# Feed-forward gate and up: two of a pair's four weight differences formed by GpSimd

## The chip, the cores and the metric

The program runs on one core of a Trainium2 chip. The metric is device time in microseconds (us), from one launch. A core has five engines with a queue of instructions each: TensorE (PE in the profile; its weight loads are PEld), VectorE (DVE), ScalarE (ACT), GpSimd (POOL) and SyncE (SP), which here only issues DMAs. They meet through semaphores.

## What is computed

The reference runs a mixture-of-experts transformer block and then two further layers on 512 tokens of 1024 features in float32. Each of these two layers has two feed-forward blocks (four in the program), and the change touches them alone:

```python
D_FF = 2816
def swiglu(x, w_gate, w_up, w_down):
    return (jax.nn.silu(x @ w_gate) * (x @ w_up)) @ w_down
...
    for layer in range(DEPTH_2):
        f = swiglu(rmsnorm(h, nw[0]), ffn_w_gate[layer, 0], ffn_w_up[layer, 0], ffn_w_down[layer, 0])
        h = h + FFN_RES_SCALE * rmsnorm(f, nw[1])
        ...
        f = swiglu(rmsnorm(h, nw[4]), ffn_w_gate[layer, 1], ffn_w_up[layer, 1], ffn_w_down[layer, 1])
        h = h + FFN_RES_SCALE * rmsnorm(f, nw[5])
```

## The kernel before

`ffn_products` runs once for each feed-forward block. Its 2816 hidden columns are 22 tiles of 128 in 11 pairs. Pair 0 is done plainly; **pairs 1 to 10** use a product scheme with seven block products where a plain 2x2 product has eight (rows of a weight block in two halves, its two column tiles, the tokens in two halves of 256). The blocks are fed to TensorE in the order B11, T1, T2, B21, T3, B22, T4 (the constants of class `Halves`, 0 to 6). The B's are plain quarters of the pair's weights; the T's are differences that have to be formed on chip:

- T1 = second column tile less the first, upper rows, written to a buffer of its own ("spare", tile `f_ffn_mixed`);
- T2 = lower right quarter less T1, over B11's place;
- T3 = lower right quarter less upper right quarter, over the latter's place;
- T4 = lower left quarter less T2, in the spare buffer.

Each quarter holds gate and up together, 128 partitions x 1024 elements, and a pair's quarters lie in `weight_pieces` or in `f_ffn_more`, by turns. `halves.place` and `halves.block` give these places.

Every product is done in three matmuls of parts, so each of the seven blocks is split: ScalarE copies it as the high part (`high`, L3042, rounded to fp32r), then VectorE subtracts that from the block and writes the low part (`low`, L3148, semaphore `w_low`). Both go into one entry of a **ring of 5** entries (`f_ffn_ring`), so each entry is refilled for the block five places on. One block is then 24 matmuls of 256 columns (`slot`).

The order of the work is written out by hand in one block with a queue for each engine. TensorE runs the slots of a pair in order. Ahead of the **last slot of a pair (T4)** it waits for `c22_ok`: VectorE must have added the bank pair of T3's slot to a kept product (L3210), since the T4 slot adds on into these banks. L3210 itself can only start when the fifth slot (T3) is complete, and the B22 slot runs meanwhile. ScalarE and VectorE run one loop over the slots: after slot n of TensorE they evacuate what it left, and then do `high(n + 5)` and `low(n + 5)`. So the next pair's first blocks are made while this pair's later slots run: `low` of B11 comes behind the third slot, `low` of T1 behind the fourth, then L3210 behind the fifth.

The differences stand inside `low` on VectorE (L3130 to L3148): T1 (L3134) ahead of the low part of B11, T2 (L3138) ahead of the low part of T1, T3 (L3140) ahead of the low part of T2, T4 (L3144) ahead of the low part of B21. One semaphore, `t_ok`, counts the four, and `high` on ScalarE waits for it at each T. T1 also waits until the previous pair's T4 has been split (`w_low`), as both use the spare buffer. The weights of a pair arrive by four DMAs from SP (`load`, L2895), issued about a pair's time ahead. GpSimd's queue holds in this block nothing but `seam.pool` (L2740, at the block's end).

```python
                if n + H.RING < entries:
                    low(n + H.RING)
```

Of the kernel before, what the change touches and what calls it, by code (L numbers as in the profile page):

```python
# [2809 lines left out]
def ffn_products(k, name, raw, u, made, w_gate, w_up, w_down, hidden, gain, next_gain, ahead, late, out, keeps):  # L2810
# [4 lines left out]
    nc = k.nc  # L2815
    H = Halves
    pairs = FF_T // 2
# [4 lines left out]
    with Stage(nc, name) as s:  # L2822
# [10 lines left out]
        pair_in, down_in = [s.sem(f"pair_in{n}") for n in range(2)], [s.sem(f"down_in{n}") for n in range(2)]  # L2833
        first_high, first_low, per_first = s.sem("first_high"), s.sem("first_low"), 2 * KD * P // FIRST
        w_high, w_low, gate_mm, up_mm = s.sem("w_high"), s.sem("w_low"), s.sem("gate_mm"), s.sem("up_mm")
        silu_ok, whole_ok = s.sem("silu_ok"), s.sem("whole_ok")
        sum_ok, sum_high, sum_low = s.sem("sum_ok"), s.sem("sum_high"), s.sem("sum_low")
        t_ok, slot_mm = s.sem("t_ok"), s.sem("slot_mm")
        seeded, p5_out, p6_out, c22_ok, c12_ok = (s.sem(n) for n in ("seeded", "p5_out", "p6_out", "c22_ok", "c12_ok"))
        silu_11, silu_12, silu_21 = s.sem("silu_11"), s.sem("silu_12"), s.sem("silu_21")  # L2840
        whole_11, whole_12, whole_21 = s.sem("whole_11"), s.sem("whole_12"), s.sem("whole_21")
# [4 lines left out]
        halves = Halves(u, sums, ring, mixed[:, 0, :], pieces)  # L2846
# [183 lines left out]
        def _(eng):  # L3030
            def high(n):
                i, p = n % H.SLOTS, 1 + n // H.SLOTS
                if i == H.B11:
                    eng.wait_ge(pair_in[p % 2], (p + 1) // 2 * 64)
                if n < 4:
                    eng.wait_ge(up_mm, n // 2 + 1)
                elif n > 4:
                    eng.wait_ge(slot_mm, n - 4)
                if i in (H.T1, H.T2, H.T3, H.T4):
                    eng.wait_ge(t_ok, (p - 1) * 4 + (H.T1, H.T2, H.T3, H.T4).index(i) + 1)  # L3040
                to = halves.entry(n).high.rearrange("p (m n) -> p m n", n=P)
                nc.scalar.activation(to, halves.place(p, i), ACT.Copy).then_inc(w_high, 1)  # L3042

# [83 lines left out]
        def _(v):  # L3127
            def low(n):
                p, i = 1 + n // H.SLOTS, n % H.SLOTS
                if i == H.B11:  # L3130
                    v.wait_ge(pair_in[p % 2], (p + 1) // 2 * 64)
                    if n:
                        v.wait_ge(w_low, 2 + n)
                    nc.vector.tensor_tensor(halves.place(p, H.T1), halves.block(p, 0, 1), halves.block(p, 0, 0), ALU.subtract).then_inc(t_ok, 1)  # L3134
                if i == H.T1:
                    v.wait_ge(t_ok, (p - 1) * 4 + 1)
                    v.wait_ge(w_low, 2 + n)
                    nc.vector.tensor_tensor(halves.place(p, H.T2), halves.block(p, 1, 1), halves.place(p, H.T1), ALU.subtract).then_inc(t_ok, 1)  # L3138
                if i == H.T2:
                    nc.vector.tensor_tensor(halves.place(p, H.T3), halves.block(p, 1, 1), halves.block(p, 0, 1), ALU.subtract).then_inc(t_ok, 1)  # L3140
                if i == H.B21:
                    v.wait_ge(t_ok, (p - 1) * 4 + 2)
                    v.wait_ge(w_low, 1 + n)
                    nc.vector.tensor_tensor(halves.place(p, H.T4), halves.block(p, 1, 0), halves.place(p, H.T2), ALU.subtract).then_inc(t_ok, 1)  # L3144
                v.wait_ge(w_high, 2 + n + 1)
                to = halves.entry(n)
                view = lambda x: x.rearrange("p (m n) -> p m n", n=P)
                nc.vector.tensor_tensor(view(to.low), halves.place(p, i), view(to.high).bitcast(F32), ALU.subtract).then_inc(w_low, 1)  # L3148
# [83 lines left out]

        @block.gpsimd
        def _(pool):
            seam.pool(pool)


# [1291 lines left out]
```

## Time and profile before

| | |
|---|---|
| median of 3 runs | 3355.5 us (3354.59 to 3365.94) |
| the profiled execution | 3354.32 us, its span 3352.5 us |
| busy in the span: PE | 2982.3 us (89%) |
| PEld | 2438.8 us (73%) |
| DVE | 1669.5 us (50%) |
| ACT | 1203.8 us (36%) |
| POOL | 371.4 us (11%) |
| mean granted TensorE clock | 0.955 of full speed |

Busy time is the time in which an engine had an instruction in work; matmuls are pipelined, so several overlap. The shares are of the whole span, which holds very different stages: the four feed-forward blocks start at about 1055, 1830, 2179 and 3010 us. "Idle before" an instruction is its engine's time with nothing in work, and the arrow names what ended it. Successive instructions of VectorE overlap by about 0.1 us in the records: the distance from start to start is a little less than the duration.

### The profile page before, as it was taken

To read this page: it belongs to the slowest core of one execution; us is meant where nothing else is said; L and a number is where in the kernel's file an instruction comes from. 1 tells how busy PE (TensorE), PEld (TensorE's weight loads), DVE (VectorE), ACT (ScalarE), POOL (GpSimd) and SP (SyncE) were. 2 spreads that over 40 slices of the span, in tenths; PEclk is the share of its full clock that TensorE was granted. 3 is DMA by queue.
4 is the path that set the end of the run, shared out by engine and by line. 5 is a ranking of instruction groups with operands and counts; after the bars stand their busy time and mean duration, and the time that the engine had idled before them with its cause. 6 is when DMAs were issued, how large, how long until landed. Compare 5 with 4: busy or idle time off the path is not lost. (4 is left out here: it accounts for less than half of the span.)

```text
span 3352.5 us, 50692 instructions
## 1 busy us (share of the span) xinstructions
PE 2982.3 (89%) x21350; PEld 2438.8 (73%) x21350; DVE 1669.5 (50%) x1988; ACT 1203.8 (36%) x1818; POOL 371.4 (11%) x255
## 2 busy tenths in 40 slices
PE   6997676977775999999878999999999999799999
PEld 4995572332224998787677998799988876689997
DVE  3227642111116883435355884487533457538853
ACT  4116410000005553425324553455434444425532
POOL 2981001000001000100020000100000007200000
PEclk8998888999996999999899999999999999899999
DMA  6533157999984433131004333143312220223322
GB/s 230 184 98 152 42 198 319 427 426 427 426 374 142 126 101 113 51 101 41 1 15 126 102 101 123 41 139 101 125 64 76 88 77 2 82 82 103 126 95 76
DMA packets 221540, 479.66 MB, mean 143 GB/s; under 512 B 17825, under 2 KB 180092, under 8 KB 207758
## 3 DMA queue, kind: packets, MB, share of 16 engines
q1 hardware_dynamic: 214250, 458.96, 37.9%
q0 software_dynamic: 6912, 16.79, 1.3%
q8 instruction: 161, 2.64, 0.3%
q10 hardware_dynamic: 164, 0.84, 0.1%
q14 instruction: 53, 0.43, 0.0%
HBM read 457.65 MB, written 27.28 MB: 145 GB/s over the span
## 5 line engine op out<-in xcount | busy, mean ns | idle before, releaser
L453 PE MATMUL psum_banks<-u_high,f_ffn_ring 128*128 128x256 f32 (+1 forms) x1408 | 406.5, 289 | 0.9 <-DVE f_ffn_ring L3178 0.9
L454 PE MATMUL psum_banks<-u_low,f_ffn_ring 128*128 128x256 f32 (+1 forms) x1408 | 405.6, 288 | 0.0
L455 PE MATMUL psum_banks<-u_high,f_ffn_ring 128*128 128x256 f32 (+1 forms) x1408 | 405.5, 288 | 0.0
L2106 PE MATMUL psum_banks<-expert_ring,experts_x_t 128*64 128x512 f32 x1024 | 232.6, 609 | 65.0 <-DMA expert_ring<-in_expert_w_gate 32.7
L453 PEld LDWEIGHTS psum_banks<-u_high,f_ffn_ring 128*128 128x128 f32 x1408 | 264.6, 188 | 10.1 <-DVE f_ffn_ring L3178 4.3
L455 PEld LDWEIGHTS psum_banks<-u_high,f_ffn_ring 128*128 128x128 f32 x1408 | 265.7, 189 | 5.9
L454 PEld LDWEIGHTS psum_banks<-u_low,f_ffn_ring 128*128 128x128 f32 x1408 | 264.5, 188 | 6.0 <-issue 0.2
L453 PE MATMUL psum_banks<-f_ffn_sums,f_ffn_ring 128*128 128x256 f32 x960 | 266.1, 277 | 0.3 <-issue 0.3
L454 PE MATMUL psum_banks<-f_ffn_sums,f_ffn_ring 128*128 128x256 f32 x960 | 266.0, 277 | 0.0
L455 PE MATMUL psum_banks<-f_ffn_sums,f_ffn_ring 128*128 128x256 f32 x960 | 266.0, 277 | 0.0
L3164 DVE TENSOR_TENSOR f_ffn_ring<-f_ffn_more,f_ffn_ring 128x2048 fp32r<-128x2048 f32 x44 | 100.9, 2293 | 292.5 <-ACT f_ffn_ring L3058 292.5
L2106 PEld LDWEIGHTS psum_banks<-expert_ring,experts_x_t 128*64 128x64 f32 x1024 | 82.5, 140 | 214.0 <-issue 211.3
L3058 ACT ACTIVATE f_ffn_ring<-f_ffn_more 128x2048 fp32r<-128x2048 f32 x44 | 84.3, 1916 | 287.5 <-PE psum_banks L455 287.5
L455 PEld LDWEIGHTS psum_banks<-f_ffn_sums,f_ffn_ring 128*128 128x128 f32 x960 | 181.1, 189 | 0.0
L453 PEld LDWEIGHTS psum_banks<-f_ffn_sums,f_ffn_ring 128*128 128x128 f32 x960 | 180.2, 188 | 0.4 <-issue 0.4
L454 PEld LDWEIGHTS psum_banks<-f_ffn_sums,f_ffn_ring 128*128 128x128 f32 x960 | 180.2, 188 | 0.0
L2189 ACT ACTIVATE experts_silu<-psum_banks 128x512 f32<-128x512 f32 x16 | 9.6, 598 | 441.2 <-PE psum_banks L2106 441.2
L2740 POOL TENSOR_TENSOR weight_pieces<-x_tokens,u_made 128x1024 f32<-128x1024 f32 x12 | 28.7, 2391 | 1177.0 <-DVE x_tokens L2673 1177.0
L453 PE MATMUL psum_banks<-f_ffn_ring 128*128 128x512 f32 x384 | 150.0, 391 | 0.5
L455 PE MATMUL psum_banks<-f_ffn_ring 128*128 128x512 f32 x384 | 149.5, 389 | 0.0
L2167 DVE TENSOR_TENSOR experts_hidden<-experts_silu,psum_banks 128x512 f32<-128x512 f32 x16 | 11.0, 688 | 278.1 <-PE psum_banks L2106 278.1
L454 PE MATMUL psum_banks<-f_ffn_ring 128*128 128x512 f32 x384 | 149.4, 389 | 0.0
(703 smaller groups left out, 7674.0 us busy)
## 6 DMA issues: line engine op xcount, KB each, us to landing
expert_ring<-in_expert_w_gate SPq DMA_DIRECT2D x32, 2048.0 KB, 37.0
expert_ring<-in_expert_w_up SPq DMA_DIRECT2D x30, 2048.0 KB, 37.3
expert_ring<-in_expert_w_down SPq DMA_DIRECT2D x28, 2048.0 KB, 37.2
f_ffn_more<-in_ffn_w_down SPq DMA_DIRECT2D x88, 512.0 KB, 4.3
weight_pieces<-in_ffn_w_gate SPq DMA_DIRECT2D x48, 512.0 KB, 4.9
weight_pieces<-in_ffn_w_up SPq DMA_DIRECT2D x48, 512.0 KB, 6.8
f_ffn_more<-in_ffn_w_gate SPq DMA_DIRECT2D x40, 512.0 KB, 4.9
f_ffn_more<-in_ffn_w_up SPq DMA_DIRECT2D x40, 512.0 KB, 6.9
```

The costliest lines, as they stand in the source:

```text
L453: nc.tensor.matmul(out, lhs.high, rhs.high, start=start, stop=False, skip_group_check=True)
L454: nc.tensor.matmul(out, lhs.high, rhs.low, start=False, stop=False, skip_group_check=True)
L455: return nc.tensor.matmul(out, lhs.low, rhs.high, start=False, stop=stop, skip_group_check=True)
L2106: last = nc.tensor.matmul(k.ps[half, bank, :], self.xt[:, q, half], self.rows_of(n, a, q * HID, HID), start=q == 0, stop=q == KD - 1)
L2167: nc.vector.tensor_tensor(self.hh[:], self.sg[:], k.ps[:, 3, :], ALU.mult).then_inc(self.h_ok, 1)
L2189: nc.scalar.activation(self.sg[:], k.ps[:, 2, :], ACT.Silu).then_inc(self.silu_ok, 1)
L2740: nc.gpsimd.tensor_tensor(self.xn[:, t % 2, :], self.k.x[:, t, :], self.next_gain, ALU.mult).then_inc(self.xg_ok, 1)
L3058: nc.scalar.activation(down_w(b % 2).high, down_raw(b % 2), ACT.Copy).then_inc(d_high, 1)
L3164: nc.vector.tensor_tensor(w.low, down_raw(b % 2), w.high.bitcast(F32), ALU.subtract).then_inc(d_low, 1)
```

## The change

GpSimd gets a loop over the pairs at the start of its queue. For each it forms T1 and, right behind, T3, each with a semaphore of its own (`t1_ok`, `t3_ok`). VectorE keeps T2 and T4, which `t_ok` now counts alone. ScalarE's `high` and VectorE's `low` wait for the matching semaphore.

```diff
+        t1_ok, t3_ok = s.sem("t1_ok"), s.sem("t3_ok")
...
-                if i in (H.T1, H.T2, H.T3, H.T4):
-                    eng.wait_ge(t_ok, (p - 1) * 4 + (H.T1, H.T2, H.T3, H.T4).index(i) + 1)
+                if i == H.T1:
+                    eng.wait_ge(t1_ok, p)
+                if i == H.T3:
+                    eng.wait_ge(t3_ok, p)
+                if i in (H.T2, H.T4):
+                    eng.wait_ge(t_ok, (p - 1) * 2 + (H.T2, H.T4).index(i) + 1)
...
                 if i == H.B11:
                     v.wait_ge(pair_in[p % 2], (p + 1) // 2 * 64)
-                    if n:
-                        v.wait_ge(w_low, 2 + n)
-                    nc.vector.tensor_tensor(halves.place(p, H.T1), halves.block(p, 0, 1), halves.block(p, 0, 0), ALU.subtract).then_inc(t_ok, 1)
                 if i == H.T1:
-                    v.wait_ge(t_ok, (p - 1) * 4 + 1)
+                    v.wait_ge(t1_ok, p)
                     v.wait_ge(w_low, 2 + n)
                     nc.vector.tensor_tensor(halves.place(p, H.T2), halves.block(p, 1, 1), halves.place(p, H.T1), ALU.subtract).then_inc(t_ok, 1)
-                if i == H.T2:
-                    nc.vector.tensor_tensor(halves.place(p, H.T3), halves.block(p, 1, 1), halves.block(p, 0, 1), ALU.subtract).then_inc(t_ok, 1)
                 if i == H.B21:
-                    v.wait_ge(t_ok, (p - 1) * 4 + 2)
+                    v.wait_ge(t_ok, (p - 1) * 2 + 1)
                     v.wait_ge(w_low, 1 + n)
                     nc.vector.tensor_tensor(halves.place(p, H.T4), halves.block(p, 1, 0), halves.place(p, H.T2), ALU.subtract).then_inc(t_ok, 1)
                 v.wait_ge(w_high, 2 + n + 1)
+                if i == H.T3:
+                    v.wait_ge(t3_ok, p)
...
         @block.gpsimd
         def _(pool):
+            for p in range(1, pairs):
+                n = (p - 1) * H.SLOTS
+                pool.wait_ge(pair_in[p % 2], (p + 1) // 2 * 64)
+                if p > 1:
+                    pool.wait_ge(w_low, 2 + n)
+                nc.gpsimd.tensor_tensor(halves.place(p, H.T1), halves.block(p, 0, 1), halves.block(p, 0, 0), ALU.subtract).then_inc(t1_ok, 1)
+                pool.wait_ge(t1_ok, p)
+                nc.gpsimd.tensor_tensor(halves.place(p, H.T3), halves.block(p, 1, 1), halves.block(p, 0, 1), ALU.subtract).then_inc(t3_ok, 1)
             seam.pool(pool)
```

VectorE's queue before, from the low part of one pair's T4 to the middle of the next pair (here the weights of the next pair are in `f_ffn_more`; L3148 is a low part):

```order
L3148 TENSOR_TENSOR f_ffn_ring<-f_ffn_mixed,f_ffn_ring 128x1024
L3134 TENSOR_TENSOR f_ffn_mixed<-f_ffn_more 128x1024
L3148 TENSOR_TENSOR f_ffn_ring<-f_ffn_more,f_ffn_ring 128x1024
L3138 TENSOR_TENSOR f_ffn_more<-f_ffn_more,f_ffn_mixed 128x8x128
L3148 TENSOR_TENSOR f_ffn_ring<-f_ffn_mixed,f_ffn_ring 128x1024
L3210 TENSOR_TENSOR f_ffn_mixed<-f_ffn_mixed,psum_banks 128x2x256
L3212 TENSOR_TENSOR f_hidden<-f_ffn_silu,psum_banks 128x256
L3140 TENSOR_TENSOR f_ffn_more<-f_ffn_more 128x8x128
L3148 TENSOR_TENSOR f_ffn_ring<-f_ffn_more,f_ffn_ring 128x1024
```

The same stretch of VectorE's queue in the changed program (L3150 is now a low part, L3140 is T2, L3212 the former L3210):

```order
L3150 TENSOR_TENSOR f_ffn_ring<-f_ffn_mixed,f_ffn_ring 128x1024
L3150 TENSOR_TENSOR f_ffn_ring<-f_ffn_more,f_ffn_ring 128x1024
L3140 TENSOR_TENSOR f_ffn_more<-f_ffn_more,f_ffn_mixed 128x8x128
L3150 TENSOR_TENSOR f_ffn_ring<-f_ffn_mixed,f_ffn_ring 128x1024
L3212 TENSOR_TENSOR f_ffn_mixed<-f_ffn_mixed,psum_banks 128x2x256
L3214 TENSOR_TENSOR f_hidden<-f_ffn_silu,psum_banks 128x256
L3150 TENSOR_TENSOR f_ffn_ring<-f_ffn_more,f_ffn_ring 128x1024
```

The row L3134 and the row L3140 are gone, so the low part of T4 is followed at once by that of the next B11, and L3212 comes as the fourth row behind the low part of T4, where L3210 was the fifth. GpSimd's queue in the changed program, at the start of the first feed-forward block, where before the branch was followed by L2740 alone:

```order
L3235 UNCONDITIONAL_BRANCH
L3242 TENSOR_TENSOR f_ffn_mixed<-f_ffn_more 128x1024
L3244 TENSOR_TENSOR f_ffn_more<-f_ffn_more 128x8x128
L3242 TENSOR_TENSOR f_ffn_mixed<-weight_pieces 128x1024
L3244 TENSOR_TENSOR weight_pieces<-weight_pieces 128x8x128
```

Ten such couples of T1 (L3242) and T3 (L3244) stand there for each of the four blocks, 80 instructions in all, and nothing but semaphore waits between them.

## Rows read from the trace of the kernel before

**Rows 1.** Windows: one pair, then 190 us of gate and up; (x) counts instructions

```profile
core 0: us, PE busy (x) PEld busy (x) DVE busy (x) ACT busy (x) POOL busy (x), PEclk, DMA share, GB/s
1107.61:1126.64 19.03, 19.03 (x170) 19.03 (x170) 15.62 (x16) 10.06 (x14) 0.00 (x0) 1.00 0.35 111
1072.00:1262.00 190.00, 190.00 (x1641) 188.38 (x1641) 154.84 (x158) 99.82 (x128) 0.00 (x0) 1.00 0.32 102
```

**Rows 2.** Waits of TensorE for VectorE's weights: us in total, times, longest

```profile
PE psum_banks L453 <- DVE f_ffn_ring L3178: 0.9, 3, 0.3
```

**Rows 3.** Timeline, VectorE, one pair's transition: start, us, line, tiles

```profile
1125.31 1.23 DVE L3148 TENSOR_TENSOR f_ffn_ring<-f_ffn_mixed,f_ffn_ring 128x1024 fp32r<-128x1024 f32 x1 [0.60 <-ACT f_ffn_ring L3042]
1126.64 1.23 DVE L3134 TENSOR_TENSOR f_ffn_mixed<-weight_pieces 128x1024 f32<-128x1024 f32 x1
1128.03 1.23 DVE L3148 TENSOR_TENSOR f_ffn_ring<-weight_pieces,f_ffn_ring 128x1024 fp32r<-128x1024 f32 x1 [0.16 <-ACT f_ffn_ring L3042]
1129.37 1.23 DVE L3138 TENSOR_TENSOR weight_pieces<-weight_pieces,f_ffn_mixed 128x1024 f32<-128x1024 f32 x1
1130.54 1.23 DVE L3148 TENSOR_TENSOR f_ffn_ring<-f_ffn_mixed,f_ffn_ring 128x1024 fp32r<-128x1024 f32 x1
1131.89 0.69 DVE L3210 TENSOR_TENSOR f_ffn_mixed<-f_ffn_mixed,psum_banks 128x512 f32<-128x512 f32 x1
```

**Rows 4.** Timeline, TensorE: first product of the pair's last weight block

```profile
1134.41 0.28 PE L453 MATMUL psum_banks<-u_high,f_ffn_ring 128*128 128x256 f32 x1
```

**Rows 5.** Timeline: the first pair's transition, then those of a slower stretch

```profile
1080.20 2.99 ACT L3042 ACTIVATE f_ffn_ring<-f_ffn_more 128x1024 fp32r<-128x1024 f32 x3 [5.00 <-PE psum_banks L455]
...
1080.27 0.69 DVE L3159 TENSOR_TENSOR f_hidden<-f_ffn_mixed,psum_banks 128x512 f32<-128x512 f32 x1 [3.41 <-PE psum_banks L455]
1080.88 1.22 DVE L3140 TENSOR_TENSOR f_ffn_more<-f_ffn_more 128x1024 f32<-128x1024 f32 x1
...
1090.15 1.23 DVE L3134 TENSOR_TENSOR f_ffn_mixed<-weight_pieces 128x1024 f32<-128x1024 f32 x1
...
1096.33 0.28 PE L453 MATMUL psum_banks<-u_high,f_ffn_ring 128*128 128x256 f32 x1
...
2250.87 1.23 DVE L3134 TENSOR_TENSOR f_ffn_mixed<-weight_pieces 128x1024 f32<-128x1024 f32 x1
...
2290.45 1.23 DVE L3134 TENSOR_TENSOR f_ffn_mixed<-weight_pieces 128x1024 f32<-128x1024 f32 x1
...
2298.64 0.28 PE L453 MATMUL psum_banks<-u_high,f_ffn_ring 128*128 128x256 f32 x1
...
2369.59 1.23 DVE L3134 TENSOR_TENSOR f_ffn_mixed<-weight_pieces 128x1024 f32<-128x1024 f32 x1
```

**Rows 6.** GpSimd's tensor operations by line: duration ns min/median/max, first and last start

```profile
L2740 POOL TENSOR_TENSOR weight_pieces<-x_tokens,u_made x12: 2366/2396/2405, 1381.7 to 2527.0; 128x1024 f32<-128x1024 f32 x12
...
L244 POOL TENSOR_TENSOR mix_in_mod_w<-mix_in_mod_w,modulation_act x28: 1885/1896/3950, 70.8 to 209.9; 128x1024 f32<-128x1024 f32 x28
...
L931 POOL TENSOR_TENSOR mix_in_mod_w<-tok,const_rope x4: 1287/1297/1311, 214.4 to 226.8; 128x512 f32<-128x512 f32 x4
```

**Rows 7.** Timeline: two-input operations of GpSimd and VectorE that meet

```profile
65.06 1.90 POOL L242 TENSOR_TENSOR log_gates<-mix_in_mod_w,modulation_act 128x1024 f32<-128x1024 f32 x1 [2.54 <-DMA mix_in_mod_w<-in_w_ada]
66.91 3.94 POOL L242 TENSOR_TENSOR tok<-mix_in_mod_w,modulation_act 128x1024 f32<-128x1024 f32 x1
...
65.69 3.40 DVE L853 TENSOR_TENSOR mix_in_w_low<-w_in_chunk,mix_in_w_high 128x2048 fp32r<-128x2048 f32 x1 [7.46 <-ACT mix_in_w_high L807]
```

**Rows 8.** Timeline: TensorE held by a late weight operation of VectorE

```profile
2546.28 2.29 DVE L853 TENSOR_TENSOR odd_in_w_low<-weight_pieces,odd_in_w_high 128x2048 fp32r<-128x2048 f32 x1 [8.85 <-ACT odd_in_w_high L807]
...
2547.04 0.28 PE L455 MATMUL psum_banks<-odd_in_w_high,u_low 128*128 128x256 f32 x1
2548.62 0.38 PE L453 MATMUL psum_banks<-odd_in_w_high,u_high 128*128 128x256 f32 x1 [1.31 <-DVE odd_in_w_low L853]
2548.84 0.28 PE L454 MATMUL psum_banks<-odd_in_w_low,u_high 128*128 128x256 f32 x1
```

## Prediction

> **What bounds the kernel now.** I read the windows first, since the change lives in the gate and up part of four feed-forward blocks and nowhere else. There TensorE is busy from end to end: 19.03 of 19.03 us in one pair, 190.00 of 190 us over ten pairs, at a granted clock of 1.00, while VectorE is busy 15.62 us of a pair and GpSimd not at all [rows 1]. Then the waits of TensorE: in all four blocks it has waited 0.9 us for VectorE's weights, at their very start [rows 2]. So a microsecond saved on VectorE is worth nothing here as such, and one in which TensorE is held goes straight into the end: the part has no slack on TensorE in which it could be made up. The question is only whether the new arrangement holds TensorE.
>
> The place to look is the transition from one pair to the next, where VectorE has its densest stretch. The timeline shows it [rows 3]: low part of T4 (1125.31), T1 (1126.64), low part of the next B11 (1128.03), T2 (1129.37), low part of T1 (1130.54), then L3210 from 1131.89 to 1132.58. TensorE's last slot of the pair starts at 1134.41 and needs L3210 [rows 4]. So the distance from T1's start to the slot's start is 7.77 us, and VectorE has 1.8 us to spare.
>
> **What the change does, part by part.**
> It takes T1 and T3 from VectorE: 80 operations of 1.23 us (1.22 in the other parity) [rows 3, 5], 98 us of busy time on an engine that TensorE doesn't wait for. Worth: 0. It adds no DMA and moves none; SP's loads hang on the same semaphore as before and each lands long before its pair begins. GpSimd's queue has nothing else in these parts, so nothing stands behind its new waits but L2740 at the block's end, long after the tenth pair.
>
> *The price on GpSimd.* The nearest row is a product of two different full streams of 128x1024 in float32: 2.40 us. The operation with a broadcast factor costs 1.90; a strided one of half the size 1.30, so 2.6 for the whole [rows 6]. T1 and T3 are two full streams read in runs of 128 elements: I take 2.40, and keep 1.90 and 2.60 as ends.
>
> *What happens where the two engines meet.* It is to be seen early in the program [rows 7]. GpSimd's operation ends at 66.96. VectorE's, with both inputs in SBUF, starts in the records at 65.69 and ends at 69.09: 3.40 us, where the same operation alone takes 2.29 [rows 8]. GpSimd's next one is on record from 66.91 and ends at 70.85: 3.94 us for a 1.90 us operation. So the two don't share. The one that came later waits until the other is done, then runs whole, ending its own duration less 0.15 us after the other's end (2.13 against 2.29; 1.76 against 1.90). And a waiting engine comes next: VectorE's operation ended with GpSimd in line, and GpSimd had its turn.
>
> A rule speaks to this. The Trainium skill, "Advanced Engine Details and Errata", section VectorE Performance Modes, says that GpSimd and those VectorE operations block each other that run in a two-port mode, and its table of instructions gives tensor_tensor no such mode; by it nothing would wait, and the change would come out at the time of before. The trace speaks against that reading [rows 7]. "SBUF — State Buffer", section Who interferes with whom, adds the case of a VectorE operation with two SBUF inputs against a GpSimd one that reads SBUF, and by that the sum below stands.
>
> *The chain now.* All operations from the low part of T4 to the low part of T1 have both inputs in SBUF. With GpSimd's T1 released when VectorE's was, at 1126.64:
> - T1 on GpSimd ends at 1126.64 + 2.40 = 1129.04. The low part of B11 is ready at 1128.03, and waits.
> - It ends at 1129.04 + 1.08 (1.23 less 0.15) = 1130.12. Meanwhile GpSimd, released by its own T1, has put T3 in line, ahead of VectorE's T2, which waits for the end of this low part.
> - T3 on GpSimd ends at 1130.12 + 2.25 = 1132.37. T2 has waited.
> - T2 ends at 1132.37 + 1.08 = 1133.45; the low part of T1 1.17 later (as 1131.77 follows 1130.60 before [rows 3]), at 1134.62.
> - L3210 ends 0.60 later (0.69, with the usual overlap of about 0.1), at 1135.22. That is 8.58 us after T1's start.
> - What a release of TensorE costs [rows 8]: VectorE's operation ends at 2548.57, the second matmul starts at 2548.84, where it follows the first by 0.12 in an unbroken stream. So the stream resumes as if it had begun 0.15 after the release: 8.73 us after T1's start.
>
> TensorE wanted the slot after 7.77. **It is held 0.96 us in each ordinary transition.** Behind L3210 VectorE has no T3 to do, so it has caught up by the next transition, and the loss neither grows nor is given back.
>
> *Other transitions* [rows 5]. Nine of a block's ten pairs have a transition ahead of them, 36 in all. The first of each block finds VectorE behind: T1 at 1090.15, the slot at 1096.33, only 6.18 us. There the removed T3 helps: the low part of T2 could start when ScalarE's first copy is done (1080.20 + 1.05, so about 1081.3) and not at 1082.0, and since VectorE then works without a pause, T1 comes 0.7 earlier, at 1089.44. 1089.44 + 8.73 - 1096.33 = 1.84 us held, four times. In the third block TensorE runs slower matmuls for a long stretch (19.79 us a pair, from the T1's at 2250.87 to 2369.59: seven transitions); there the distance is 8.19, and the hold 0.54. Sum: 25 x 0.96 + 7 x 0.54 + 4 x 1.84 = 24.0 + 3.8 + 7.4 = **35 us**.
>
> *Edits that I cost at nothing.* T1 and T3 of a block's first pair run on GpSimd as soon as the weights are in, beside VectorE's sums; they may delay these by up to 4.8 us less the 2.5 they take off. Cover: VectorE idles 3.41 us before 1080.27, waiting for TensorE [rows 5]; without that cover it would cost up to 2 us a block. T3's result is needed two slots after it is ready, and T2's by ScalarE at about 1131.9: it comes at 1133.45, and delays a copy whose slot is three places off.
>
> The profiled execution took 3354.3 us, 1.2 below the median of the runs; 3354.3 + 35.2 = 3389.5. **I predict 3390 us.**
>
> **The rivals.**
> *It just fits (not slower).* The chain holds GpSimd's price twice. At 1.90 us each, as with the broadcast factor, L3210's release would come at 7.73 us, just inside 7.77: ordinary transitions cost nothing, the first ones 0.84 each, and the time is 3354.3 + 3.4 = 3358 us. It decides at a price of 1.92. For it: the rows show that price for this size. Against: all rows with two full streams show 2.37 or more.
> *They don't block each other (not slower).* The two-port rule above, or operands that happen not to meet: T1 and T3 run in the shadow, VectorE gains, TensorE had no gap, 3354 us. Against: the trace [rows 7].
> *More than the hold.* Strided reading at 2.60 us adds 0.4 to each transition, 36 x 0.4 = 14: 3404 us. Or the gaps leave TensorE in the slower matmuls of the third block's stretch: 0.75 us more a pair, less 0.42 us of hold, 25 x 0.33 = 8: 3398 us. For it: that stretch exists and the trace gives no cause. Against: after a 1.3 us gap [rows 8] the matmuls go on 0.12 apart.
> *Faster.* Nothing waits for VectorE that it would release sooner; only if the slower stretch is absent by chance, some 7 us, less than 0.5%.
> That the change doesn't do what it says is out: the order shows the 80 operations on GpSimd, and none of the two kinds on VectorE.
>
> **How the numbers follow.** The forecast has 0.74, more than the hold 0.08, just fits 0.08, no blocking 0.06, faster 0.04. About 0.5% (17 us) is what a measurement of this kernel can tell from no change. Slower by more than that: 0.74 + 0.08 = 0.82, of which a price near 2.1 would take back little; within it: 0.08 + 0.06 = 0.14; faster by more: 0.04. The range: with a price halfway between 1.90 and 2.40, the holds are 0.46, 0.04 and 1.34, 17 us in all, 3371 us; with 2.60 it is 3404. The runs' own spread adds 3 to 4 us each way: 3368 to 3408. Left out are the two cases near 3356 and the faster one, 0.18.
>
> **What would show it.** Right: T1 and T3 on GpSimd, of which T3 lasts about 3.3 us in the records; the low part of B11 about 2.1 us and T2 about 3.2 us instead of 1.23; a wait of TensorE for the former L3210 in nearly every transition, some 35 us over 36; pairs of 20.0 us. Wrong step by step: T1 other than 2.40 shows the price wrong; records of 1.2 us on VectorE the blocking; T2 ahead of T3 the order of turns. The prediction is wrong altogether if TensorE shows no wait for the former L3210 while the other steps hold.

## The result and the profile after

The changed kernel is slower, by about 1%. The runs of it that count took 3393.71, 3394.11 and 3402.33 us (a fourth, of 3583.9 us at a granted clock of 0.819 on average, is left out), the kernel before 3355.54 (median of four). The ratio is 1.0081, its 95% interval 1.0042 to 1.012; the medians of these few runs (3394.1 and 3355.5) lie 38.6 us or 1.15% apart, near its upper end. The profiled execution took 3393.7 us, with a span of 3391.9: 39.4 us more than that of before, where the prediction had 35.2.

The page of the changed kernel, its span, busy times, and the two rows of costly groups on TensorE's first product of a slot:

```profile
span 3391.9 us, 50774 instructions
PE 3008.7 (89%) x21350; PEld 2446.4 (72%) x21350; DVE 1690.6 (50%) x1908; ACT 1203.0 (35%) x1818; POOL 599.1 (18%) x335
...
L453 PE MATMUL psum_banks<-u_high,f_ffn_ring 128*128 128x256 f32 (+1 forms) x1408 | 411.9, 293 | 24.6 <-DVE f_ffn_mixed L3212 23.7
...
L453 PEld LDWEIGHTS psum_banks<-u_high,f_ffn_ring 128*128 128x128 f32 x1408 | 265.0, 188 | 41.4 <-DVE f_ffn_mixed L3212 30.9
```

L3212 is the former L3210, VectorE's sum that TensorE's last slot of a pair needs. The list of TensorE's waits (tile, line, releaser: idle us, times, longest) says the same. The list of the kernel before has no such line for L3210. The 0.9 us of [rows 2] are a different wait, and still there; new is

```profile
PE psum_banks L453 <- DVE f_ffn_mixed L3212: 23.7, 36, 2.6
```

36 times, which is once in each transition. The 23.7 us are TensorE's idle time between the modelled end of one matmul and the start of the next; the delay of the stream is longer. Measured as below, at the second matmul of each slot, the 36 holds come to 33.4 us. The timeline of the pair of [rows 3, 4] shows one. VectorE:

```profile
1125.18 1.23 DVE L3150 TENSOR_TENSOR f_ffn_ring<-f_ffn_mixed,f_ffn_ring 128x1024 fp32r<-128x1024 f32 x1 [0.60 <-ACT f_ffn_ring L3047]
1127.97 2.07 DVE L3150 TENSOR_TENSOR f_ffn_ring<-weight_pieces,f_ffn_ring 128x1024 fp32r<-128x1024 f32 x1 [1.56 <-ACT f_ffn_ring L3047]
1130.14 3.23 DVE L3140 TENSOR_TENSOR weight_pieces<-weight_pieces,f_ffn_mixed 128x1024 f32<-128x1024 f32 x1
1133.30 1.21 DVE L3150 TENSOR_TENSOR f_ffn_ring<-f_ffn_mixed,f_ffn_ring 128x1024 fp32r<-128x1024 f32 x1
1134.43 0.67 DVE L3212 TENSOR_TENSOR f_ffn_mixed<-f_ffn_mixed,psum_banks 128x512 f32<-128x512 f32 x1
```

GpSimd in the same stretch (T1, then T3):

```profile
1126.56 2.40 POOL L3242 TENSOR_TENSOR f_ffn_mixed<-weight_pieces 128x1024 f32<-128x1024 f32 x1 [14.30 <-DVE f_ffn_ring L3150]
1129.04 3.26 POOL L3244 TENSOR_TENSOR weight_pieces<-weight_pieces 128x1024 f32<-128x1024 f32 x1
```

And TensorE:

```profile
1134.06 0.28 PE L454 MATMUL psum_banks<-u_low,f_ffn_ring 128*128 128x256 f32 x1
1134.17 0.28 PE L455 MATMUL psum_banks<-u_high,f_ffn_ring 128*128 128x256 f32 x1
1135.16 0.39 PE L453 MATMUL psum_banks<-u_high,f_ffn_ring 128*128 128x256 f32 x1 [0.71 <-DVE f_ffn_mixed L3212]
1135.39 0.28 PE L454 MATMUL psum_banks<-u_low,f_ffn_ring 128*128 128x256 f32 x1
```

The reader is to see a relay. T1 (1126.56 to 1128.96) makes the low part of B11 last 2.07 us; T3, next in line, starts in the records at 1129.04 but lasts 3.26, to 1132.30; T2 comes up behind it and lasts 3.23; the low part of T1 and L3212, which were 1.2 and 0.7 us as ever, are late behind T2. L3212 ends at 1135.10, 8.54 us after T1's start (predicted 8.58). Unheld, the second matmul of the slot would have started at 1134.40, 0.23 after the last one before the gap by the 0.113 us of this stream; it started at 1135.39: a hold of 0.99 us (predicted 0.96). In the first transition of the first block the second matmul comes at 1095.31, where the unbroken stream would have had it at 1093.44: 1.87 us (predicted 1.84). The first transitions of the other three blocks held TensorE for 1.23, 2.87 and 1.23 us. In the second and fourth block TensorE came up to them at 0.118 us a matmul and not 0.113; in the third T1 started 5.7 us ahead of the slot (6.8 in the first block) and had itself to wait for VectorE (3.24 us).

All durations of T2 and T3, by line (ns: least, median, most), show that nearly every pair goes so:

```profile
L3242 POOL TENSOR_TENSOR f_ffn_mixed<-weight_pieces x20: 2402/2407/3243, 1086.5 to 3233.1; 128x1024 f32<-128x1024 f32 x20
...
L3244 POOL TENSOR_TENSOR weight_pieces<-weight_pieces x20: 3257/3261/3420, 1089.0 to 3235.6; 128x1024 f32<-128x1024 f32 x20
...
L3140 DVE TENSOR_TENSOR weight_pieces<-weight_pieces,f_ffn_mixed x20: 1224/3234/3241, 1090.1 to 3236.7; 128x1024 f32<-128x1024 f32 x20
```

The windows of [rows 1] for ten pairs of each block: TensorE was busy for 190.00 of 190 us, and now (columns: window, length, then busy us and count of PE, PEld, DVE, ACT, POOL, the granted clock, DMA)

```profile
1072.00:1262.00 190.00, 183.91 (x1560) 181.12 (x1559) 151.86 (x133) 94.55 (x122) 51.01 (x18) 1.00 0.32 101
1845.00:2035.00 190.00, 184.84 (x1494) 179.07 (x1493) 155.09 (x135) 95.41 (x121) 51.00 (x18) 1.00 0.35 110
```

VectorE is not lighter: it lost 25 us of operations in a block and its records still fill 152 and 155 us, since time spent in line counts as busy. The granted clock is 1.00 as before.

**Where the 39 us lie.** From VectorE's first gate/up operation of a block to its first down operation, the four blocks took 208.80, 207.92, 214.70 and 207.92 us before, and take 220.69, 218.79, 220.58 and 218.79 now: +11.9, +10.9, +5.9, +10.9, together 39.5. That is as much as the whole span grew by, but in part by chance: the stretches ahead of the first, second and third block changed too, by -4.1, +5.3 and -1.1 us, and cancel. The profiles of all kernels differ so: outside gate and up they took between 2489 and 2501 us by TensorE's records (the kernel before 2492). A pair's period, T1's start to T1's start, was 19.04 us (19.79 in the slower stretch of the third block). Now it has two values, as GpSimd's timeline of the second block shows:

```profile
1875.87 2.40 POOL L3242 TENSOR_TENSOR f_ffn_mixed<-weight_pieces 128x1024 f32<-128x1024 f32 x1 [19.13 <-DVE f_ffn_ring L3150]
...
1895.92 2.40 POOL L3242 TENSOR_TENSOR f_ffn_mixed<-f_ffn_more 128x1024 f32<-128x1024 f32 x1 [14.31 <-DVE f_ffn_ring L3150]
...
1916.26 2.41 POOL L3242 TENSOR_TENSOR f_ffn_mixed<-weight_pieces 128x1024 f32<-128x1024 f32 x1 [14.60 <-DVE f_ffn_ring L3150]
...
1936.32 2.40 POOL L3242 TENSOR_TENSOR f_ffn_mixed<-f_ffn_more 128x1024 f32<-128x1024 f32 x1 [14.30 <-DVE f_ffn_ring L3150]
```

20.05, 20.34, 20.06. The first is 19.04 + 1.00, the second 19.79 + 0.55: the pair in between ran its matmuls at the slower pace, 0.118 us apart where the others are 0.113 apart. Of the 32 ordinary transitions 13 are of the longer kind, three or four in each block.

### The profile page after: what moved, and what is told of

Read it like the earlier page. It is cut to its first block and busy times, and to the rows that moved or that the text cites. A ratio compares the mean times of both kernels' runs of the same rounds, so it can differ in the third digit from the quotient of the medians.

```text
span 3391.9 us, 50774 instructions
## 1 busy us (share of the span) xinstructions
PE 3008.7 (89%) x21350; PEld 2446.4 (72%) x21350; DVE 1690.6 (50%) x1908; ACT 1203.0 (35%) x1818; POOL 599.1 (18%) x335
## 5 line engine op out<-in xcount | busy, mean ns | idle before, releaser
L453 PE MATMUL psum_banks<-u_high,f_ffn_ring 128*128 128x256 f32 (+1 forms) x1408 | 411.9, 293 | 24.6 <-DVE f_ffn_mixed L3212 23.7
L2106 PE MATMUL psum_banks<-expert_ring,experts_x_t 128*64 128x512 f32 x1024 | 243.4, 632 | 53.7 <-DMA expert_ring<-in_expert_w_gate 29.4
L3150 DVE TENSOR_TENSOR f_ffn_ring<-weight_pieces,f_ffn_ring 128x1024 fp32r<-128x1024 f32 x100 | 139.1, 1391 | 65.1 <-ACT f_ffn_ring L3047 63.3
L3150 DVE TENSOR_TENSOR f_ffn_ring<-f_ffn_more,f_ffn_ring 128x1024 fp32r<-128x1024 f32 x100 | 134.6, 1349 | 56.1 <-ACT f_ffn_ring L3047 55.1
```

The lines of the kernel that those rows point to most:

```text
L453: nc.tensor.matmul(out, lhs.high, rhs.high, start=start, stop=False, skip_group_check=True)
L2106: last = nc.tensor.matmul(k.ps[half, bank, :], self.xt[:, q, half], self.rows_of(n, a, q * HID, HID), start=q == 0, stop=q == KD - 1)
```

## The experiments

Of the 12 runs six take the changed kernel apart, two rebuild its loss by other means or repeat it, and four follow a gain that came unasked. In these sessions the kernel before ran at medians of 3368.9 to 3373.7 us, between 3346 and 3386, and not at 3355. It wasn't profiled there; the kernels below that TensorE goes through unheld show blocks at 19.79 us a pair in place of 19.04, up to all four, each worth 7 us, and I take that for the main cause. No run shows it, and the rest of the program varies too. So times are compared within a session, and the periods of the pairs read beside them.

**1. Is VectorE's time worth anything, and which side of GpSimd's work blocks?** The first kernel drops T1 and T3 from both engines; the second keeps GpSimd busy for as long, and writing to the same places, but reading nothing.

```diff
 # e1_no_t1_t3, GpSimd's loop
-                nc.gpsimd.tensor_tensor(halves.place(p, H.T1), ...).then_inc(t1_ok, 1)
-                pool.wait_ge(t1_ok, p)
-                nc.gpsimd.tensor_tensor(halves.place(p, H.T3), ...).then_inc(t3_ok, 1)
+            nc.gpsimd.memset(halves.spare, 0.0).then_inc(t1_ok, 1)
 # e2_write_only: each of the two becomes
+                for m in range(3):
+                    done = nc.gpsimd.memset(halves.place(p, H.T1), 0.0)
```

> This kernel leaves T1 and T3 out: neither engine forms them, GpSimd only fills the spare buffer once per feed-forward block, and VectorE's queue is that of the changed kernel. Theory (the hold comes from the two engines meeting; VectorE's own time is worth nothing in gate and up): TensorE waits nowhere for the former L3210, low parts and T2 last 1.22 us, time 3354 us, within 0.3% of before. Rival (the gate and up part gains from a lighter VectorE, and the change loses more than the whole of its loss elsewhere): clearly under 3340 us. Rival (the loss comes from the new semaphores and waits of VectorE and ScalarE, not from GpSimd's work): still some 3390 us.

> Here GpSimd keeps its place, waits and semaphores, but instead of T1 and T3 it does three fills each of the same destination (writes only, no reads; T1's and T3's values are left out). A fill of this size took 0.95 us before, so T1's signal comes after about 2.9 to 3.0 us, later than the 2.40 us of the real T1. Theory (a read port that both need is held whole): VectorE's operations stay at 1.2 us, T2 starts about 0.3 us later than before, L3212 still in time: no wait of TensorE, 3355 us. Rival (it is the lateness of GpSimd's results that holds the chain, whatever it does to memory): as the signals are later than in the changed kernel, the hold is at least 1 us in each transition, 3392 us or more. Rival (any access of GpSimd blocks): low part of B11 about 2 us, 3390 us.

Without T1 and T3: 3372.3 us, ratio 1.0002 (0.9976 to 1.0028). TensorE doesn't wait once for the sum of its last slot, and T2 lasts 1.22 us. The 80 operations are worth nothing on VectorE, as predicted. With writes alone: 3370.9 us, 0.9995 (0.9982 to 1.0008). GpSimd of the second kernel, then VectorE:

```profile
1127.67 2.99 POOL L3246 MEMSET f_ffn_mixed<- 128x1024 f32 x3 [12.99 <-DVE f_ffn_ring L3151]
1130.71 2.99 POOL L3253 MEMSET weight_pieces<- 128x1024 f32 x3
```

```profile
1129.11 1.22 DVE L3151 TENSOR_TENSOR f_ffn_ring<-weight_pieces,f_ffn_ring 128x1024 fp32r<-128x1024 f32 x1 [1.56 <-ACT f_ffn_ring L3048]
1130.69 1.23 DVE L3141 TENSOR_TENSOR weight_pieces<-weight_pieces,f_ffn_mixed 128x1024 f32<-128x1024 f32 x1 [0.35 <-POOL f_ffn_mixed L3246]
1131.85 1.23 DVE L3151 TENSOR_TENSOR f_ffn_ring<-f_ffn_mixed,f_ffn_ring 128x1024 fp32r<-128x1024 f32 x1
1132.99 0.68 DVE L3213 TENSOR_TENSOR f_ffn_mixed<-f_ffn_mixed,psum_banks 128x512 f32<-128x512 f32 x1
```

T2 waits 0.35 us for T1's stand-in by its semaphore, and then all operations last what they last alone, with GpSimd at work through the whole stretch. Six tenths of a microsecond more of GpSimd in the first place (2.99 against 2.40) cost nothing. So GpSimd's writes don't block, and T1's mere lateness doesn't hold TensorE. What the changed kernel does beyond this one is to read and subtract.

**2. Which of the two operations costs?** One of them goes back to VectorE, where it stood before.

```diff
 # e3_t1_only: T3 on VectorE again
-                pool.wait_ge(t1_ok, p)
-                nc.gpsimd.tensor_tensor(halves.place(p, H.T3), ...).then_inc(t3_ok, 1)
+                if i == H.T2:
+                    nc.vector.tensor_tensor(halves.place(p, H.T3), ...).then_inc(t3_ok, 1)
 # e4_t3_only: T1 on VectorE again
-                nc.gpsimd.tensor_tensor(halves.place(p, H.T1), ...).then_inc(t1_ok, 1)
+                    nc.vector.tensor_tensor(halves.place(p, H.T1), ...).then_inc(t1_ok, 1)
```

> T1 on GpSimd, T3 back on VectorE in its old place. Theory: the chain to the end of L3212 is T1 2.40 + low B11 1.08 + T2 1.33 + low T1 1.17 + L3212 0.60, with 0.15 of restart 6.7 us after the start of T1, inside the 7.77: no hold in ordinary transitions, about 0.6 us in the first of each block (6.18 there): 3354.3 + 2.3 = 3357 us. Rival (each of the two operations on GpSimd costs half of the loss): 3374 us.

> T3 on GpSimd, T1 back on VectorE. T3 is released at the end of T1, at the same moment at which the low part of B11 is ready. Theory: if GpSimd gets its turn first, restart comes 8.1 us after T1's start: 0.35 us of hold in ordinary transitions, 1.2 in the first ones, 14 us in all, 3368 us; if VectorE comes first, 7.85 us, 0.1 us of hold and some 6 us in all, 3360 us. Rival (half of the loss each): 3374 us. Rival (only T1's lateness matters): 3354 us.

T1 alone on GpSimd: 3373.4 us, 0.9995 (0.9973 to 1.0016). Only the low part of B11 is blocked (1.96 us in nearly all ordinary transitions, up to 3.34 in the first ones), and VectorE's slack of 1.8 us takes that in. T3 alone: 3375.1 us, 1.0003 (0.999 to 1.0015). GpSimd has its turn first here, and the low part of B11 behind it lasts 3.41 us. Its waits:

```profile
PE psum_banks L453 <- DVE f_ffn_mixed L3215: 1.6, 2, 1.1
```

In blocks 2 to 4 the pairs last 19.30 us, the 19.04 of before and a hold of 0.26, too short to be seen as idle time; in block 1 they last 19.79 without a hold. Each operation alone costs nothing to 0.3 us a pair, both together 1.0: the loss is what sticks out over a slack, not a sum of two prices.

**3. The same work in another order.** T3 waits for T2 and so no longer stands ahead of it; or L3212 goes ahead of T2 in VectorE's program.

```diff
 # e5_t3_behind_t2, GpSimd's loop
-                pool.wait_ge(t1_ok, p)
+                pool.wait_ge(t_ok, (p - 1) * 2 + 1)
 # e8_l3212_first: T2 and T1's low part behind L3212 and L3214
-                if n + H.RING < entries:
+                if i == 4 and n - 1 + H.RING < entries:
+                    low(n - 1 + H.RING)
+                if i != 3 and n + H.RING < entries:
```

> The changed kernel with one wait altered: GpSimd forms T3 only when VectorE's T2 is done, so both operations stay on GpSimd and the same reads meet later. Theory: VectorE goes from T2 straight into the low part of T1, GpSimd waits for that; restart would come 6.7 us after T1's start, inside 7.77 (and inside 6.9 in the first transitions): no wait of TensorE; T3 ends about 1 us into the next low part, which has room. Time 3354 us, perhaps some us less if TensorE's slower stretch stays out. Rival (the sum of GpSimd's port time in a pair is what costs, wherever it falls): as the changed kernel, 3390 us.

> The changed kernel with VectorE's T2 and low part of T1 put behind L3212 and L3214 instead of ahead of them; T1 and T3 stay on GpSimd, with all its port time. Theory: while GpSimd has the port for T3 (about 1130.1 to 1132.4 in the time of the pair shown), L3212 and L3214, which have one operand in PSUM, run in its shadow; T2 follows when the port is free. The last slot of a pair is released in time: no wait of TensorE for L3212, pairs of 19.04 or 19.79 us, time as before. Rival (the sum of port time in a pair costs): still 20 us a pair and some 3395 us.

T3 behind T2: 3373.0 us, 1.0005 (0.9987 to 1.0024). GpSimd, then VectorE:

```profile
1124.73 2.41 POOL L3242 TENSOR_TENSOR f_ffn_mixed<-weight_pieces 128x1024 f32<-128x1024 f32 x1 [10.50 <-DVE f_ffn_ring L3150]
1129.62 3.32 POOL L3244 TENSOR_TENSOR weight_pieces<-weight_pieces 128x1024 f32<-128x1024 f32 x1 [2.49 <-DVE weight_pieces L3140]
```

```profile
1128.32 1.23 DVE L3140 TENSOR_TENSOR weight_pieces<-weight_pieces,f_ffn_mixed 128x1024 f32<-128x1024 f32 x1
1129.46 1.22 DVE L3150 TENSOR_TENSOR f_ffn_ring<-f_ffn_mixed,f_ffn_ring 128x1024 fp32r<-128x1024 f32 x1
1130.60 0.68 DVE L3212 TENSOR_TENSOR f_ffn_mixed<-f_ffn_mixed,psum_banks 128x512 f32<-128x512 f32 x1
...
1131.53 2.50 DVE L3150 TENSOR_TENSOR f_ffn_ring<-weight_pieces,f_ffn_ring 128x1024 fp32r<-128x1024 f32 x1
```

GpSimd does exactly the work of the changed kernel, and T3 is as slow (3.32). But it is T3 that now waits for VectorE, and the blocked operation (2.50) is one that TensorE needs much later. One wait moved, and the loss is gone. L3212 ahead of T2 does the same: 3370.3 us, 1.0007 (0.9991 to 1.0023), no wait of TensorE, pairs of 19.04 in blocks 1, 2 and 4 and 19.79 in block 3. Its trace also shows what GpSimd does not block. GpSimd, then VectorE:

```profile
1127.12 3.26 POOL L3246 TENSOR_TENSOR weight_pieces<-weight_pieces 128x1024 f32<-128x1024 f32 x1
```

```profile
1129.68 0.69 DVE L3212 TENSOR_TENSOR f_ffn_mixed<-f_ffn_mixed,psum_banks 128x512 f32<-128x512 f32 x1 [1.55 <-PE psum_banks L455]
```

L3212, with one input in PSUM and one in SBUF, runs from start to end inside T3 and lasts the 0.69 us that it lasts alone. So GpSimd, while it reads, blocks the operations of VectorE that have both inputs in SBUF, and not this one.

**4. Is a late L3212 enough, without GpSimd?** In the kernel before, T1 is done four times in a row, so that L3210 (here L3215) is late by VectorE alone.

```diff
 # e6_dve_t1_x4, on the kernel before
-                    nc.vector.tensor_tensor(halves.place(p, H.T1), ...).then_inc(t_ok, 1)
+                    for m in range(4):
+                        done = nc.vector.tensor_tensor(halves.place(p, H.T1), ...)
```

> The kernel before with T1 formed four times in a row on VectorE (the same values each time), GpSimd doing nothing. It lengthens the same chain by three operations of 1.23 us plus 0.1 us of wait each, less 0.16 us of idle time: 3.85 us. Theory (the chain has 1.9 us to spare, and what goes beyond holds TensorE one for one): 2.0 us of hold in ordinary transitions, 1.5 in slow ones, 3.4 in the first: 25 x 2.0 + 7 x 1.5 + 4 x 3.4 = 74 us, 3428 us. Rival (a longer chain on VectorE alone is hidden, only the meeting with GpSimd costs): 3354 us.

3457.6 us, 1.0252 (1.0227 to 1.0276), against 3368.9: 85 us by the ratio. VectorE:

```profile
1135.74 5.00 DVE L3138 TENSOR_TENSOR f_ffn_mixed<-weight_pieces 128x1024 f32<-128x1024 f32 x4
...
1144.26 0.68 DVE L3215 TENSOR_TENSOR f_ffn_mixed<-f_ffn_mixed,psum_banks 128x512 f32<-128x512 f32 x1
```

L3215 ends 9.20 us after T1's start, and with the 0.15 of the release that is 9.35, 1.58 over the distance of 7.77. The pairs grew by more, from 19.04 to 21.17, 2.13 us: at this size of hold T1 itself starts 0.47 us later against the slots, as the slots that VectorE's ring work waits for are late too. Some pairs last 22.27 us, and that isn't the slower pace. Soon behind ten of the holds, all of them 2.05 us or longer, the matmuls are 0.213 us apart for some 3 us, as here (window, length, then busy us and count of PE, PEld, DVE, ACT, POOL, the granted clock, DMA):

```profile
1102.70:1106.30 3.60, 3.60 (x20) 3.60 (x19) 3.60 (x5) 0.81 (x2) 0.00 (x0) 0.53 0.00 0
```

TensorE had been held for 2.5 us just before, and its granted clock fell from 1.00 to 0.53 on this window's average, to the lower of its two levels (1.2 GHz, where the rest runs at 2.4). In the ten stretches some 160 matmuls took 0.10 us more each, about 16 of the 85 us. Other holds of 2.06 us have none behind them, and neither has any hold of the changed kernel. So lateness of this one sum holds TensorE by itself and in all 36 transitions; that the hold is the chain less the distance holds for the small one of the change, and not for a larger one.

**5. The change once more.**

> The changed kernel itself once more, beside the kernel before and the two variants below, because the kernel before took 3346 to 3383 us in another session and not the 3354 to 3366 seen first. Its traces differ in TensorE's pace: a pair of gate and up takes 19.04 us or 19.79 us, and a block keeps the pace that it has. Theory: in the changed kernel each hold starts the stream anew, so paces mix from pair to pair (20.04 or 20.34 us), its time is 3391 to 3405 us whatever the session, and the ratio depends on how many of the four blocks of before run at 19.79: 1.012 with none or one, 1.006 with three. Rival (the loss is a fixed factor or amount): the same 39 us over before as in the first traces, 3410 us here if before takes 3373.

3396.6 us (3388 to 3402), against 3370.8 of before in the same session: 1.0079 (1.0056 to 1.0101). TensorE waits 23.1 us over 36 for L3212, and the pairs are again a mix of 20.04 and 20.34. The changed kernel's own time is that of the first session; it is the kernel before that is 15 us slower here. The loss is thus not a fixed number: 26 us here and 39 in the first session, which fits a kernel before that runs more of its blocks at 19.79 us a pair.

**6. A shorter T3, and a gain that wasn't expected.** The gate half of T3 stays on GpSimd, the up half goes back to VectorE behind L3212 and L3214.

```diff
 # e9_t3_half and e10_t3_half_again
-                nc.gpsimd.tensor_tensor(halves.place(p, H.T3), ...).then_inc(t3_ok, 1)
+                nc.gpsimd.tensor_tensor(gate(halves.place(p, H.T3)), ...).then_inc(t3_ok, 1)
+                if i == H.T2:
+                    nc.vector.tensor_tensor(up(halves.place(p, H.T3)), ...).then_inc(t3_ok, 1)
```

> The changed kernel with T3 halved: GpSimd forms the gate half (128x512), VectorE the up half in T3's old place. Theory (the price of T3 stands once in the chain): 2.25 becomes about 1.1, so the restart comes 7.6 us after T1's start, inside 7.77: no hold in ordinary transitions, 0.7 us in the first of each block: 3 us over before. Rival (each operation of GpSimd costs a fixed turn, whatever its length): the hold stays near 1 us, 35 us over before.

> The kernel with T3 halved once more, since it came out 0.3% ahead of the kernel before, which no part of the theory so far gives. Its trace has all four blocks at 19.04 us a pair behind a short hold in the first transition. Both theories below expect the ratio again, 0.996 to 0.998; were it a chance of the first session, 1.00.

3357.6 us, 0.9968 (0.9949 to 0.9987), and again 3357.8 us, 0.9956 (0.9934 to 0.9979). VectorE and, in the second fence, GpSimd:

```profile
1126.87 2.06 DVE L3153 TENSOR_TENSOR f_ffn_ring<-weight_pieces,f_ffn_ring 128x1024 fp32r<-128x1024 f32 x1 [1.56 <-ACT f_ffn_ring L3047]
1129.04 2.13 DVE L3140 TENSOR_TENSOR weight_pieces<-weight_pieces,f_ffn_mixed 128x1024 f32<-128x1024 f32 x1
1131.09 1.21 DVE L3153 TENSOR_TENSOR f_ffn_ring<-f_ffn_mixed,f_ffn_ring 128x1024 fp32r<-128x1024 f32 x1
1132.23 0.67 DVE L3215 TENSOR_TENSOR f_ffn_mixed<-f_ffn_mixed,psum_banks 128x512 f32<-128x512 f32 x1
```

```profile
1125.45 2.40 POOL L3245 TENSOR_TENSOR f_ffn_mixed<-weight_pieces 128x1024 f32<-128x1024 f32 x1 [14.40 <-DVE f_ffn_ring L3153]
1127.93 2.16 POOL L3248 TENSOR_TENSOR weight_pieces<-weight_pieces 128x512 f32<-128x512 f32 x1
```

Half of T3 takes 1.10 us off T3's record (3.26 to 2.16) and off T2's (3.23 to 2.13). L3215 ends at 1132.90, 7.45 us after T1's start and with the release 7.60, just inside 7.77, and the ordinary hold is gone. Only the first transition of a block has one (0.3 to 2.0 us in the two profiles). That explains why it doesn't lose. That it wins comes from the pace: in both profiled executions all four blocks ran at 19.04 us a pair, while that of the kernel before shows 19.79 in most of one block, and that of the kernel without T1 and T3 in all four. The first matmul of a slot, in the same 150 us (1100 to 1250) of the kernel without T1 and T3, then of this one (count, busy us, mean ns; a few records are missing from each):

```profile
L453 PE MATMUL psum_banks<-u_high,f_ffn_ring 128*128 128x256 f32 x235 | 66.0, 281 | 0.0
```

```profile
L453 PE MATMUL psum_banks<-u_high,f_ffn_ring 128*128 128x256 f32 x250 | 69.0, 276 | 0.0
```

I took the block's one hold for the cause: the matmul stream is broken at its start and might resume at the better pace. Two kernels put such a hold, and nothing else, into the kernel before.

```diff
 # e11_one_hold_short (range 1) and e12_one_hold_long (range 2), on the kernel before
+                    for m in range(1 if p == 2 else 0):
+                        nc.vector.tensor_tensor(halves.place(p, H.T1), ...).then_inc(again, 1)
+                        v.wait_ge(again, m + 1)
```

> The kernel before with T1 formed twice on VectorE in pair 2 of each block alone (same values), GpSimd doing nothing: the first transition's chain grows by 1.3 us, a hold of some 0.7 us, the others stay as they are. Theory (a short hold starts TensorE's stream anew, and it then tends to the 19.04 us pace, which it keeps): as the halved T3, ratio 0.996 to 0.998, with most blocks at 19.04. Rival (the gain of the halved T3 comes from a lighter VectorE): 1.001, as before with 3 us of holds added.

> As the last one with T1 three times in pair 2: a hold of about 2.0 us in the first transition of each block. If the pace behind any hold is drawn as in the changed kernel (12 or 13 of 32 pairs at the slow pace), about 3 blocks in 8 run slow: 3354 + 4 x 2 + 1.5 x 6 = 3371 us, near the kernel before in its 3371 us sessions. If every hold leads to the fast pace: 3361 us, 0.997.

The theory fell. With the short hold: 3369.0 us, 0.9996 (0.9979 to 1.0014). Block 1 ran at 19.79, blocks 2 to 4 at 19.04; the hold came out at 0.03 us in blocks 1 and 2, and at 1.28 and 0.66 in blocks 3 and 4. With the longer hold, of 1.3 to 2.1 us in every block: 3380.6 us, 1.0018 (1.0 to 1.0036), three blocks of four at 19.79. So a hold alone doesn't give the gain. Nor does VectorE's lighter load alone, which the kernels of experiments 1 and 3 had as well and gained nothing by.

The traces show one more difference, for which none of the runs was made. In each of the eight blocks of these two kernels TensorE is interrupted a second time, 8.2 to 8.4 us behind the first, by 0.03 to 0.04 us, where it enters the slot of T2. In block 1 of the short hold:

```profile
1104.07 0.31 PE L453 MATMUL psum_banks<-f_ffn_sums,f_ffn_ring 128*128 128x256 f32 x1
1104.22 0.28 PE L454 MATMUL psum_banks<-f_ffn_sums,f_ffn_ring 128*128 128x256 f32 x1
```

For this slot TensorE waits for ScalarE's L3097 (`seeded`), which ended at 1103.95 and had itself waited for VectorE. From there on the pace was 0.118 us a matmul in four of the eight blocks, which had run at 0.113 since the first interruption. In the eight blocks of the two profiles with half of T3 there is no second interruption; where it would be, ScalarE's operation ends 7.63 us behind the held matmul (block 1 of the first profile), and in the kernel with the long hold 8.15. So the gain may need both at once, a hold that restarts the stream and a VectorE that doesn't break it again. That is read from the traces and **not tested**, and why a broken stream takes the one pace or the other **stays open**.

## Why the prediction was right, and by what it missed

**The bound.** Right: nothing is gained by a lighter VectorE (1.0002 with T1 and T3 gone altogether), and TensorE has no slack.

**The price on GpSimd, 2.40 us.** Right: 2.407 in the median, so the strided reads cost nothing, and *it just fits* (at 1.90) was out.

**The blocking.** Right, and its reason is now shown, which before was one meeting of two engines [rows 7]: operations that read block (2.07, 3.26, 3.23), writes alone don't (1.22 to 1.23 beside GpSimd at work), and a VectorE operation with one input in PSUM isn't blocked (0.69). This decides against the reading that only two-port modes matter, the rival *they don't block each other*. "SBUF — State Buffer" of the Trainium skill, section Who interferes with whom, has it as the runs do: a VectorE operation with two SBUF inputs against a GpSimd one that reads SBUF.

**The order of turns.** Right here: T3 gets its turn ahead of T2, since VectorE waits on a semaphore between the low part of B11 and T2. As a rule ("a waiting engine comes next") it was too wide: with T3 behind T2, VectorE's next operation was not waiting, and GpSimd did not come next. Moving T3 behind T2 took away the whole loss, which makes this the step on which the result hangs.

**The hold.** Right in size in the ordinary transitions: 0.99 for 0.96. In the first ones 1.84 was right for the first block (1.87) and not for the others (1.23, 2.87, 1.23); that the four sum to 7.2, where 7.4 was forecast, is luck. In the ordinary ones the chain ended 0.04 us sooner than reckoned, the slot stood 0.05 nearer to T1's start (7.72), and the stream resumed 0.18 after the release instead of 0.15.

**The sum, 35.2 us against 39.5.** The step that missed is the pace. It took the slower pace for a property of the third block, which would keep its seven slow pairs ("7 x 0.54") and add none elsewhere ("25 x 0.96"). In truth the pace often changes at a hold: 13 of 32 ordinary pairs are slow, three or four in each block. What decides it no run shows. Recounted from the traces, over the 32 ordinary transitions the pairs took 30.5 us more (27.8 forecast): 26.9 in blocks 1, 2 and 4, for 23.0 of the forecast's, and 3.6 in block 3. The first transitions held TensorE for 7.2 us. Ahead of them the blocks took 2.3 us more, 1.07 in the first and 0.6 in the second and fourth each, for which the sum had no term, and behind the last transition the third block took 0.5 less. 30.5 + 7.2 + 2.3 - 0.5 = 39.5. The rival *more than the hold* had this mechanism, all pairs of the faster blocks slow at 0.33 each for 8 us; 9 of 24 were, at 0.30 each, about a third of its 8 us.

That the change costs nothing at its other places fits the traces, which show no new wait there, but their sum (0.1 us) doesn't prove it, as it hides changes of 4 and 5 us that cancel. That the loss depends on the kernel before's own pace was foreseen only for one stretch (7 us); it came to 39 us in the first session and 26 in a later one. The forecast of 3390 us for the changed kernel itself fits both (3394 and 3397).

## What to carry to other kernels

Work moved from VectorE to GpSimd isn't free of VectorE: where both inputs of both are in SBUF, lay the two queues side by side with the rule of these traces, "one at a time, each ends its own time after the other, and an engine that waits for a semaphore loses its turn", and follow the chain to the operation that the busiest engine needs next. It is the order that costs: let the other engine's second operation wait for the one it would overtake, or put the urgent operation ahead, and the same work was free here (ratios 1.0005 and 1.0007). And before a loss of some tenths of a per cent is told from one pair of runs, look whether the kernel before has states of its own.

## What the runs showed of the hardware

- A long stream of 256-column matmuls has two paces at the same granted clock of 1.00, 0.113 and 0.118 us a matmul (19.04 and 19.79 us for a pair of 168). In the profiles of the kernel before, the changed one and the two with one hold, all 44 changes of pace that I find lie at a broken interval, the shortest of 0.144 us, where 0.113 or 0.118 is the rule. At 7 us a block, four blocks could make 28 us of the kernel before's spread, 3346 to 3386 (an estimate; it was profiled once).
- A VectorE operation that follows another without a wait keeps its turn ahead of a GpSimd operation: in the kernel with T3 behind T2, T3 was released at T2's end and still got its turn only after the low part of T1 had run (3.32 us for 2.41).
- Memsets on GpSimd, reading nothing, run beside two-input operations of VectorE with neither slowed: 2.99 us for three in both places, 1.22 to 1.23 on VectorE.
- While GpSimd reads two operands from SBUF, a VectorE operation with one input in PSUM isn't slowed (0.69 us inside T3, L3212 ahead of T2).
- A hold of 1.6 us by the chain became 2.1 us in the period (T1 four times on VectorE): a hold that is long enough moves the start of the next chain as well. Behind ten of its holds, of 2.05 us and more, the granted clock also fell for some 3 us (matmuls 0.213 us apart, 0.53 of full speed on average in the window shown).
